# Expert rows gathered as four quarter rows and turned by VectorE instead of TensorE

**Profile.** One profiled execution on the slowest core, in us unless ns is written; L12 is line 12 of the kernel. 1 busy time (PEld: TensorE's weight loads), 2 busy tenths in 40 slices (PEclk: granted clock), 3 DMA queues, 4 the chain that ended last, 5 costly groups with the idle time before them and its releaser, 6 DMA issues.

```text
span 888.0 us, 12530 instructions
## 1 busy us (share of the span) xinstructions
PE 861.7 (97%) x4274; PEld 724.4 (82%) x4274; DVE 699.5 (79%) x754; ACT 571.1 (64%) x611; POOL 120.0 (14%) x153
## 2 busy tenths in 40 slices
PE   6998999999999998999999999999999999999995
PEld 6996888888888997787888888888888888888874
DVE  5898764554554798779889989988898899898996
ACT  6557453443443638467777777777777777778773
POOL 2233010000000305349200001001001010010401
PEclk9999999999999999999999999999999999999999
DMA  9608485555554452349999999999999999999981
GB/s 322 256 1 282 150 294 192 185 190 191 188 172 134 163 190 96 118 174 328 383 376 382 389 385 382 384 383 382 388 380 388 375 380 384 393 377 386 396 313 47
DMA packets 128958, 250.39 MB, mean 282 GB/s; under 512 B 10278, under 2 KB 51340, under 8 KB 128924
## 3 DMA queue, kind: packets, MB, share of 16 engines
q1 hardware_dynamic: 124960, 236.22, 74.0%
q0 software_dynamic: 2480, 8.95, 2.8%
q10 hardware_dynamic: 1484, 4.77, 1.3%
HBM read 242.04 MB, written 7.86 MB: 281 GB/s over the span
## 4 chain that ended last, share of the span: by engine, by line
PE 90%; DVE 4%; ACT 2%; issue 1%; POOL 1%; DMA 1%; ACTq 0%; POOLq 0%; DVEq 0%
PE bank L1570 28%; PE bank L1572 28%; PE bank L1571 28%; PE bank L1636 1%; DVE w_lo L1128 1%; PE bank L1983 1%; ACT pr L985 1%; PE bank L1593 1%; ACT w_hi L851 1%; DMA yg<-in_kv_norm 1%; PE bank L1967 0%; PE bank L1663 0%; ACT act_hi L873 0%; ACTq L423 0%; PE bank L1817 0%
## 5 line engine op out<-in xcount | busy, mean ns | idle before, releaser
L1128 DVE TENSOR_TENSOR w_lo<-raw,w_hi 128x2048 fp32r<-128x2048 f32 (+3 forms) x224 | 509.2, 2281 | 97.3 <-ACT w_hi L851 96.8
L851 ACT ACTIVATE w_hi<-raw 128x2048 fp32r<-128x2048 f32 (+3 forms) x224 | 425.3, 1903 | 100.9 <-PE bank L1572 100.8
L1570 PE MATMUL bank<-w_hi,act_lo 128*128 128x512 f32 (+1 forms) x720 | 284.4, 395 | 4.6 <-DVE act_lo L1330 2.6
L1572 PE MATMUL bank<-w_hi,act_hi 128*128 128x512 f32 (+1 forms) x720 | 280.5, 390 | 0.0
L1571 PE MATMUL bank<-w_lo,act_hi 128*128 128x512 f32 (+1 forms) x720 | 280.1, 389 | 0.0
L1570 PEld LDWEIGHTS bank<-w_hi,act_lo 128*128 128x128 f32 x720 | 136.1, 189 | 35.7 <-issue 9.2
L1572 PEld LDWEIGHTS bank<-w_hi,act_hi 128*128 128x128 f32 x720 | 135.9, 189 | 27.6
L1571 PEld LDWEIGHTS bank<-w_lo,act_hi 128*128 128x128 f32 x720 | 136.2, 189 | 25.8
L1570 PE MATMUL bank<-w_hi,sm_lo 128*128 128x512 f32 (+1 forms) x336 | 133.5, 397 | 0.0
L1572 PE MATMUL bank<-w_hi,sm_hi 128*128 128x512 f32 (+1 forms) x336 | 130.6, 389 | 0.0
L1571 PE MATMUL bank<-w_lo,sm_hi 128*128 128x512 f32 (+1 forms) x336 | 130.0, 387 | 0.0
(11 more groups left out here) (265 smaller groups left out, 748.1 us busy)
## 6 DMA issues: line engine op xcount, KB each, us to landing
raw<-in_expert_w_gate SPq DMA_DIRECT2D x112, 512.0 KB, 5.6
raw<-in_expert_w_up SPq DMA_DIRECT2D x112, 512.0 KB, 6.6
raw<-in_expert_w_down SPq DMA_DIRECT2D x112, 512.0 KB, 5.9
raw<-in_dense_w_gate SPq DMA_DIRECT2D x22, 512.0 KB, 3.8
raw<-in_dense_w_up SPq DMA_DIRECT2D x22, 512.0 KB, 4.9
raw<-in_dense_w_down SPq DMA_DIRECT2D x22, 512.0 KB, 4.4
raw<-in_w_in SPq DMA_DIRECT2D x16, 512.0 KB, 6.1
raw<-in_w_out SPq DMA_DIRECT2D x16, 512.0 KB, 4.5
```

Source lines behind the costliest of these rows:

```text
L851: act.activation(w_hi[:, split_slot(first, c), 0:width], raw[:, raw_slot(first, c), 0:width], ACT.Copy).then_inc(hi_made, 1)
L1128: dve.tensor_tensor(w_lo[:, s, 0:width], raw[:, raw_slot(first, c), 0:width], w_hi[:, s, 0:width].bitcast(F32), ALU.subtract).then_inc(lo_ ...
L1570: pe.matmul(o, a_l, b_h, start=start, stop=False, **k)
L1572: return pe.matmul(o, a_h, b_h, start=False, stop=stop, **k)
```

**Old kernel.**

| what | value |
|---|---|
| time, median of 3 | 891.63 us |
| profiled execution: its own time; its span | 889.8 us; 888.0 us |
| busy share of the span: TensorE, VectorE, ScalarE, POOL | 97%, 79%, 64%, 14% |
| window 500 to 560 us: TensorE, VectorE, ScalarE, POOL busy | 60.00, 54.04, 45.58, 2.34 us |
| window 560 to 620 us: the same | 60.00, 53.96, 45.59, 2.33 us |
| data moved in the window 560 to 620 us | 382 GB/s |
| idle before ScalarE's high parts, 430 to 850 us, ended by TensorE | 52.3 us, 76 times |
| idle before VectorE's low parts, 430 to 850 us, ended by ScalarE | 42.3 us, 99 times |
| the indirect DMA of a job's rows, issue to landing | 9.1 us median of 7 |

**Task.**

```python
h2 = rmsnorm(x, norm_ffn[l])
logits = t @ router_w                       # t is h2 as (256, 1024)
top_v, top_i = lax.top_k(logits, 2)
top_w = jax.nn.softmax(top_v, axis=-1)
gates = jnp.sum(jax.nn.one_hot(top_i, 8) * top_w[..., None], axis=1)
for e in range(8):                          # wg, wu: 1024 x 1792, wd: 1792 x 1024
    out = out + gates[:, e:e + 1] * ((silu(t @ wg[e]) * (t @ wu[e])) @ wd[e])
x = rmsnorm(x + out, norm_final)
```

**Patch.** The normed rows are stored to HBM with their columns rearranged by ScalarE in two copies (in the first job), so that each row falls into four quarters of 1 KB. POOL makes a replicating 128x128 matrix and two small tables as further constants, ahead of the second layer's last norm factors. For a later job the token numbers are spread over four columns by VectorE, replicated by a second small product of TensorE, and turned into piece numbers by VectorE; four indirect DMAs fetch 128 quarter rows each. VectorE then turns the pieces in 32x32 blocks with two instructions, after chunk 17's low part. ScalarE takes the high part from SBUF, and POOL, not VectorE, subtracts the low part. TensorE's eight transposes are gone, and the selection matrix and token list are made earlier in the job.

```diff
@@ job_rest (order of VectorE's and ScalarE's work in a job)
+            between("matrix")
             turned(0)
             chunk(7)
-            between(3)
             chunk(8)
+            between("spread")
             chunk(9)
+            between("pieces")
             finish(1)
...
             between(6)
+            between("turn")
             chunk(18)
@@ POOL, constants
                     pool.tensor_copy(tokens_h[:], tokens[:])
+                    step(pool.memset(replicate[:], 0.0))
+                    for c in range(4):
+                        step(pool.affine_select(out=replicate[:], in_=replicate[:], compare_op=ALU.not_equal, fill=1.0, base=-32 * c,
+                                                pattern=[[0, 4], [-1, 32]], channel_multiplier=1))
+                    step(pool.memset(quarter_of[:], 1.0))
+                    step(pool.affine_select(out=quarter_of[:], in_=quarter_of[:], compare_op=ALU.is_ge, fill=0.0, base=0,
+                                            pattern=[[-32, 4]], channel_multiplier=1))
+                    step(pool.affine_select(out=quarter_of[:], in_=quarter_of[:], compare_op=ALU.is_ge, fill=0.0, base=31,
+                                            pattern=[[32, 4]], channel_multiplier=-1))
+                    step(pool.tensor_tensor(quarter_no[:], quarter_of[:], i8[:, 0:4], ALU.mult))
+                    for n in (2, 1):
+                        step(pool.tensor_tensor(quarter_no[:, 0:n], quarter_no[:, 0:n], quarter_no[:, n:2 * n], ALU.add))
...
@@ POOL, gathers
+            def gather_rows():
+                for g in range(4):
+                    pool.indirect_dma_start(row_pieces[:, g, :], None, rows_normed.rearrange("t (q f) -> (t q) f", q=4),
+                                            bass.IndirectOffsetOnAxis(ap=piece_rows[:, g:g + 1], axis=0)).then_inc(job_rows_in, 16)
+            def rows_low(i):
+                for k in range(2):
+                    w = slice(4 * k, 4 * k + 4)
+                    pool.wait_ge(gathered_hi_made, 2 * i + k + 3)
+                    pool.tensor_tensor(act_lo[:, w, 0:P], turned_rows[:, w, :], act_hi[:, w, 0:P].bitcast(F32),
+                                       ALU.subtract).then_inc(gathered_lo_made, 1)
...
-                pool.wait_ge(slot_tokens_ready, i + 1)
+                pool.wait_ge(piece_rows_ready, i + 1)
                 pool.sem_inc(job_gather_begun, 1)
-                pool.indirect_dma_start(job_rows, None, rows_normed[:, :],
-                                        bass.IndirectOffsetOnAxis(ap=slot_tokens[:, 0:1], axis=0)).then_inc(job_rows_in, 16)
+                gather_rows()
+                rows_low(i)
@@ ScalarE
-            for b in range(NB):
-                act.wait_ge(halves_normed, 2 * b + 2)
-                act.dma_start(rows_normed[b * P:(b + 1) * P, :], xn[:, b, :]).then_inc(normed_stored, 16)
...
+            def permute(b):
+                act.wait_ge(halves_normed, 2 * b + 2)
+                act.activation(rows_by_quarter[:, b, :].rearrange("p (q k t) -> p q k t", q=4, k=KT),
+                               xn[:, b, :].rearrange("p (k q t) -> p q k t", k=KT, q=4), ACT.Copy).then_inc(rows_permuted, 1)
@@ VectorE
+            def turn_rows(j):
+                dve.wait_ge(gathered_lo_made, j * 2)
+                dve.wait_ge(job_rows_in, j * 64)
+                for k in range(2):
+                    ins = dve.transpose(turned_rows[:, 4 * k:4 * k + 4, :].rearrange("p k (g t) -> p g k t", g=4),
+                                        row_pieces[:, :, 128 * k:128 * k + 128].rearrange("p g (k t) -> p g k t", k=4))
+                ins.then_inc(rows_turned_round, 1)
...
-                        dve.tensor_copy(slot_tokens[:], bank[0][:, 0:1]).then_inc(slot_tokens_ready, 1)
+                        dve.tensor_tensor(spread[:], quarter_of[:], bank[7][:, 0:1].to_broadcast([P, 4]),
+                                          ALU.mult).then_inc(slot_tokens_spread, 1)
+                    elif s == "pieces":
+                        dve.wait_ge(piece_rows_summed, i + 1)
+                        dve.tensor_scalar(piece_rows[:], bank[7][:, 8:12], 4.0, quarter_no[:, 0:1], ALU.mult,
+                                          ALU.add).then_inc(piece_rows_ready, 1)
+                    else:
+                        turn_rows(i + 1)
@@ TensorE
-            def gather_rows(j):
-                pe.wait_ge(job_rows_in, j * 16)
-                for kt in range(KT):
-                    ins = pe.transpose(bank[kt // 4][:, (kt % 4) * P:(kt % 4 + 1) * P], job_rows[:, kt * P:(kt + 1) * P], ident[:])
-                    if kt % 4 == 3:
-                        ins.then_inc(gather_done, 1)
+            def spread_tokens(j):
+                pe.wait_ge(slot_tokens_spread, j)
+                pe.matmul(bank[7][:, 8:12], replicate[:], spread[:], start=True, stop=True).then_inc(piece_rows_summed, 1)
...
-                gate_up(1, (1, 2, 3))
+                gate_up(1, (1, 2))
+                if more:
+                    list_tokens(i + 1)
+                gate_up(1, (3,))
+                if more:
+                    spread_tokens(i + 1)
...
                 gate_up(3, range(2))
-                if more:
-                    gather_rows(i + 1)
                 down(4)
```

More of the change, by code:

```diff
@@ L205, in trunk @@
         row_i = over("row_i", [P, TOP_K, NB], I32)
-        job_rows = back[:, 0, 0, :]
+        row_pieces = back[:, 0, 0, :].rearrange("p (g f) -> p g f", g=4)
+        rows_by_quarter = back[:, 1, :, :]
+        turned_rows = back[:, 0, 1, :].rearrange("p (k n) -> p k n", k=KT)
+        replicate = over("replicate", [P, P], F16)
+        quarter_of, quarter_no = over("quarter_of", [P, 4], F32), over("quarter_no", [P, 4], F32)
+        spread = over("spread", [P, 4], F16)
         tokens, tokens_h = over("tokens", [P, NB], F32), over("tokens_h", [P, NB], F16)
-        slot_tokens = over("slot_tokens", [P, 1], I32)
+        piece_rows = over("piece_rows", [P, 4], I32)
         ident_h = over("ident_h", [P, P], F16)
@@ L349, in trunk @@
         first_places_read = sem("first_places_read")
+        rows_permuted = sem("rows_permuted")
         normed_stored = sem("normed_stored")
         slot_tokens_summed = sem("slot_tokens_summed")
-        slot_tokens_ready = sem("slot_tokens_ready")
+        slot_tokens_spread = sem("slot_tokens_spread")
+        piece_rows_summed = sem("piece_rows_summed")
+        piece_rows_ready = sem("piece_rows_ready")
+        rows_turned_round = sem("rows_turned_round")
         job_gather_begun = sem("job_gather_begun")
@@ L798, in _ @@
             ins.then_inc(columns_ready, 1)
+            def gather_rows():
[8 more added lines that the diff above has]
+                                       ALU.subtract).then_inc(gathered_lo_made, 1)
+            pool.wait_ge(normed_stored, 16 * NB)
+            pool.wait_ge(piece_rows_ready, 1)
+            gather_rows()
             pool.tensor_scalar(reach[:, 0, :], i8[:], float(P), -1.0, ALU.mult, ALU.add)
@@ L818, in _ @@
             pool.wait_ge(rows_wanted, 1)
-            pool.wait_ge(normed_stored, 16 * NB)
             last = pool.value_load(jobs[0:1, 0:1], min_val=E - 1, max_val=E - 1 + MORE)
-            with pool.Fori(0, last) as i:
-                pool.wait_ge(slot_tokens_ready, i + 1)
+            rows_low(0)
+            with pool.Fori(1, last) as i:
+                pool.wait_ge(piece_rows_ready, i + 1)
                 pool.sem_inc(job_gather_begun, 1)
-                pool.indirect_dma_start(job_rows, None, rows_normed[:, :],
-                                        bass.IndirectOffsetOnAxis(ap=slot_tokens[:, 0:1], axis=0)).then_inc(job_rows_in, 16)
+                gather_rows()
+                rows_low(i)
             pool.wait_ge(all_y_stored, 1)
@@ L1053, in _, with first_gathered, gathered, store_normed @@
             act.activation(tw[:, 0, :], dif[:], ACT.Tanh, scale=0.5).then_inc(top_weight_steps, 1)
-            for b in range(NB):
-                act.wait_ge(halves_normed, 2 * b + 2)
-                act.dma_start(rows_normed[b * P:(b + 1) * P, :], xn[:, b, :]).then_inc(normed_stored, 16)
             act.activation(idle[:], mhalf[:, 0:1], ACT.Silu)
-            def gathered(j):
+            def first_gathered():
                 for k in range(2):
-                    act.wait_ge(gather_done, 2 * j + k + 1)
+                    act.wait_ge(gather_done, k + 1)
                     act.activation(act_hi[:, 4 * k:4 * k + 4, 0:P], bank[k][:].rearrange("p (k n) -> p k n", k=4),
                                    ACT.Copy).then_inc(gathered_hi_made, 1)
+            def gathered(j):
+                act.wait_ge(rows_turned_round, j)
+                for k in range(2):
+                    act.activation(act_hi[:, 4 * k:4 * k + 4, 0:P], turned_rows[:, 4 * k:4 * k + 4, :],
+                                   ACT.Copy).then_inc(gathered_hi_made, 1)
+            def permute(b):
+                act.wait_ge(halves_normed, 2 * b + 2)
```

(52 more changed lines are left out.)

**Estimate beforehand.** TensorE's queue was taken to bound the expert stage. From 891.6 us, less 2.5 gained there, plus 4 for the chain before the router and 1 for a lower clock, the forecast was 894 us, range 888.5 to 900.

**After the run.** New time over old: 0.9979, so close to no change.

| | median | ratio to before |
|---|---|---|
| before, 20 runs | 890.12 us (888.78 to 892.42) | |
| after, 20 runs | 888.30 us (887.28 to 891.26) | 0.9979 (95% interval 0.9972 to 0.9987) |

The kernel became faster by 1.8 us, 0.21%. The further runs of the kernel before gave it 890.12 us, where its first three had 891.63. Some executions of every kernel have a lower granted clock over the whole (0.991 to 0.995, not 0.997 or more; in three of the traces 7 to 10 us at half the clock ahead of the expert stage) and take 1 to 3 us longer, so small differences are read from stretches of the traces and not from medians alone.

What follows compares the result with a forecast made beforehand.

Steps and rivals of the forecast that it cites:

- ScalarE's copies: Before the router: ScalarE's two rearranging copies were claimed to fall in an idle stretch, with no cost put on them.
- What bounds the stage: Expert stage: TensorE was claimed to set the pace, busy 60.00 of every 60 us, with neither loads nor VectorE ending its waits.
- The worth of the transposes: Expert stage, TensorE: eight transposes push a job's next product back by 0.79 us; removing them in seven jobs saves 5.5 us.
- The price of the small product: Expert stage, TensorE: one extra small product per job, with weights to load, costs about 0.1 us, 0.7 in all.
- VectorE's turning in a tight place: Between low parts of chunks 17 and 18: two 0.6 us passes make TensorE wait 0.25 us a job, 1.8 in all.
- POOL's subtractions: Expert stage: subtractions on POOL have room, but may hold VectorE up in turn, 0.5 us in all.
- The chain to the router: Before the router: POOL's new constants take about 7.8 us, bringing the norm's factor near 385 and VectorE 4 us late.
- the 1 us for a lower clock: A lower clock after the longer pause before the router was claimed to cost another microsecond.
- The starting value: Whole kernel: the sum started from 891.6 us for the kernel before.
- The prediction's case for the other side: Constants cost only 1 us of the chain, chunk 18 is not late: 888.0 us; chance of faster 0.14.

**Why the prediction was wrong.**

It forecast 894 us, slower by 2.5 us, within 888.5 to 900. Measured were 888.30 us after 890.12 before, faster by 1.8 us and just below the range. The main cause of the gain is that TensorE, busy for all of the expert stage, lost work from its queue: with the eight transposes of a job's rows left out of the kernel before and nothing put in, the time fell to 884.82 us (ratio 0.9929), 0.85 us for each of seven jobs. The change keeps about half of that, 0.42 us a job: some 0.2 us go to one more small product and the new place of the older one, and 0.3 us to waiting for VectorE, which turns the rows now. In the first job it pays 1.6 us once for ScalarE's copies.

- **What bounds the stage: right.** The prediction took TensorE's queue for the limit, and not the loads. Without the transposes the loads went from 385 to 390 GB/s in the same window and TensorE stayed busy for 60.00 of 60 us.
- **The worth of the transposes: mis-sized.** It put 0.79 us a job, the delay of the one product behind them. Measured were 0.91 us in the stretch of a job that holds them, as the product behind that one starts late too, and 0.85 us for the whole job.
- **The price of the small product: about right.** Put at 0.1 us a job; one such product alone cost 0.13 us, and the time rose by the ratio 1.0013. Listing and spreading the tokens together cost 0.19 us a job.
- **VectorE's turning in a tight place: right.** Two passes of 0.6 us each and a wait of 0.25 us a job were forecast; the passes took 1.30 us together and the wait was 0.30 us. With the block transposes left out of the change, the stretch of a job that holds them was 0.91 us shorter than in the kernel before, not 0.61, and the kernel took 886.81 us.
- **POOL's subtractions: right about the outcome.** POOL and VectorE do slow each other: two subtractions took 6.33 us on POOL, and a pair of VectorE's low parts 5.78 us, not 4.49. With the subtractions back on VectorE the time was 888.09 us, the same. The prediction put 0.5 us on it; measured was no difference.
- **The chain to the router: the step that failed.** The prediction said that POOL's new constants take 7.8 us, so that the norm's factor comes 4 us late. It took 1.40 us as the price of a 128x128 selection, from a row in which the selection had begun under a 2.29 us low part of VectorE and ended 0.15 us behind it. Four float32 selections put into the kernel before at that place took 1.69 us together, and the time stayed at 890.15 us (ratio 0.9996). In the change the four took 1.68 us together, not 5.6, and all new constants 3.6 us (376.02 to 379.63), of which 2.28 us fell into POOL's idle time, so that the factor came 1.3 us later; VectorE used to want it 1.6 us after it came. So this chain cost nothing, and the 1 us for a lower clock did not come either: the clock was 1.00 in the window from 376 to 390 us. These two terms, 4 and 1 us, are more than the 4.3 us between the forecast change of +2.5 and the measured -1.8.
- **ScalarE's copies: a miss the other way.** The prediction laid them in an idle stretch. But ScalarE, which first waits for the number of jobs, began them at 396.42 and ended at 398.43; the high part of the first job's chunk 3 began at 398.94, not 397.02, and TensorE's first turn of hidden values came 1.61 us late. Moved behind later chunks they cost that turn nothing, yet the kernel took 887.85 us, only 0.45 us less: TensorE now stood still for 1.14 us behind that turn, where its load of the number of jobs took 1.33 us instead of 0.49. Why that load took longer is open.
- **The starting value.** The sum began at 891.6 us, the median of three runs; twenty gave 890.12. The prediction's case for the other side (the constants cost 1 us, the next chunk is not late) adds up to 888.3 us by its own terms, not to the 888.0 it gives. That this is the measured time is luck: the chunk was late, the constants cost nothing, and the start was 1.5 us lower.

The Trainium skill, in "SBUF — State Buffer", section "SBUF: two separate sides", calls the port pair that VectorE and POOL share "an exclusive lock, not a bandwidth split", held for a whole instruction, and counts VectorE's operations with two SBUF inputs among those that contend, against a POOL operation that reads SBUF. The traces agree: VectorE's low part has two such inputs, and POOL's two subtractions ended 1.16 and 1.15 us behind the low parts that they ran beside, while those low parts in turn took 2.48 and 3.28 us, not 2.29. The selection of 0.31 us took 1.40 us and ended 0.15 us behind the low part, so that its own time did not come on top in full. The same skill, in "GPSIMD Engine Reference", section "4.1 Engine selection", puts two-input elementwise work at about twice VectorE's time. The 1.16 us left to one subtraction behind VectorE's low part agree with that, against 0.64 us for one on VectorE; the pair as a whole took 6.33 us against 1.28, since waiting came on top.

**What to carry to other kernels.**

Before a duration of POOL goes into a sum, look at what VectorE ran beside it: a step that ends right behind a long VectorE instruction shows that instruction's end, not its own price. Where TensorE's queue is full, price what leaves or enters it by the stretch between two marks of the queue and not by one gap, since the product after next starts late as well. Work moved off the full engine has to land where the receiving engine has room at that very place; VectorE, idle for 10% of a job, still delayed the next chunk by 0.3 us. And before a wait is named as the cause of lost time, compare the two in time: VectorE's 1.47 us of waiting ended 2 us after TensorE's gap had ended, and the gap had another cause.

**What the runs showed of the hardware that was not expected.**

- A 128x128 selection of POOL took 0.31 us in float16 and 0.31 us in float32, both with VectorE idle and beside VectorE's sums that have one input in a bank, and 1.40 us in float32 beside VectorE's long subtraction.
- TensorE's load of the number of jobs into a register took 0.49 us in seven traces and 1.33 us in the one with ScalarE's copies moved. It stands right ahead of the loop, and TensorE's next product began 0.6 us behind its end.
- POOL's small steps took 0.2 us in a pause of VectorE and up to 2.3 us beside its long subtractions: POOL's tables were ready at 408.70 us with VectorE idle for 3.1 us in that stretch, and at 410.92 us without that pause.
- Four gathers of 128 quarter rows (1 KB each) landed 6.9 us (median) each behind their issue, where one gather of whole rows needed 9.1 us; POOL's queue took 2.9% of the DMA engines, not 2.8%, for the same 8.95 MB, and 389 GB/s were moved in the window 500 to 560 us, where it had been 385. POOL's time to issue them rose from 15.5 to 55.6 us in all, and TensorE stayed busy for 59.99 of 60 us.
- A 128x4 float16 product with 128x128 weights cost TensorE's full queue 0.13 us.
